# A decoder layer on eight cores: the second norm's row tiles turned by DMA transposes in place of TensorE

**Profiler page.** One profiled execution on the slowest core, in us unless ns is written; L12 is line 12 of the kernel. 1 busy time (PEld: TensorE's weight loads), 2 busy tenths in 40 slices (PEclk: granted clock), 3 DMA queues, 4 the chain that ended last, 5 costly groups with the idle time before them and its releaser, 6 DMA issues.

```text
span 1955.6 us, 31273 instructions; the slowest of 8 cores (1942.7 to 1955.6 us)
## 1 busy us (share of the span) xinstructions
PE 1923.4 (98%) x12272; PEld 1001.7 (51%) x12272; DVE 734.6 (38%) x1416; ACT 371.8 (19%) x871; POOL 175.5 (9%) x201
## 2 busy tenths in 40 slices
PE   7999999999999999999999999999999999999998
PEld 6655565545555555345554545454545454544443
DVE  4446788622222222135115151515151424333236
ACT  3455555411111111123110000010000000000023
POOL 1221320100000010000010000000000000001000
PEclk9999999999999999999999999999999999999999
DMA  8993543635555574927084453535354553626324
GB/s 178 183 163 46 74 55 53 84 50 66 65 66 65 65 108 77 268 32 99 22 129 66 65 79 51 87 44 86 44 86 54 76 71 60 85 46 88 52 63 166
DMA packets 210169, 162.14 MB, mean 83 GB/s; under 512 B 15525, under 2 KB 194407, under 8 KB 206249
## 3 DMA queue, kind: packets, MB, share of 16 engines
q0 software_dynamic: 200448, 123.74, 46.6%
q1 hardware_dynamic: 9578, 36.39, 5.7%
HBM read 273.75 MB, written 14.03 MB: 147 GB/s over the span
## 4 chain that ended last, share of the span: by engine, by line
PE 94%; DMA 4%; ACT 1%; issue 1%; DVE 0%; DVEq 0%; SPq 0%; ACTq 0%; POOL 0%; POOLq 0%
PE psum L561 80%; PE psum L658 11%; DMA arena<-w_o 2%; DMA arena<-w_in 2%; DMA arena<-x_ext 1%; PE psum L743 1%; PE psum L715 1%; PE psum L732 1%; PE psum L870 0%; PE psum L631 0%; ACT arena L1031 0%; DVE arena L1500 0%; ACT arena L943 0%; PE psum L787 0%; PE psum L769 0%
## 5 line engine op out<-in xcount | busy, mean ns | idle before, releaser
L561 PE MATMUL psum<-arena 128*128 128x512 bf16 (+3 forms) x9488 | 1605.8, 332 | 11.4 <-ACT arena L949 6.7
L561 PEld LDWEIGHTS psum<-arena 128*128 128x128 bf16 x9488 | 816.6, 98 | 793.6 <-issue 15.7
L1465 DVE TENSOR_TENSOR arena<-arena,psum 128x512 bf16<-128x512 f32 (+1 forms) x132 | 73.2, 554 | 602.5 <-PE psum L561 602.5
L1475 DVE TENSOR_TENSOR arena<-arena,psum 128x512 f32<-128x512 f32 x360 | 246.3, 687 | 74.2 <-PE psum L561 73.6
L658 PE MATMUL psum<-arena 128*128 128x512 bf16 x1024 | 237.5, 378 | 0.0
L1108 ACT ACTIVATE arena<-psum 128x512 f32<-128x512 f32 (+1 forms) x132 | 64.7, 490 | 885.7 <-PE psum L561 885.7
L658 PEld LDWEIGHTS psum<-arena 128*128 128x128 bf16 x1024 | 95.0, 97 | 98.1
L1399 DVE TENSOR_TENSOR arena<-arena,psum 128x512 f32<-128x512 f32 (+1 forms) x48 | 26.6, 555 | 253.6 <-PE psum L561 253.6
L1076 ACT ACTIVATE arena<-psum 128x512 f32<-128x512 f32 (+1 forms) x96 | 47.1, 490 | 322.0 <-PE psum L561 322.0
L452 POOL DMA_DIRECT2D arena<-w_g x22 | 25.2, 1146 | 708.2 <-PE psum L561 708.2
L452 POOL DMA_DIRECT2D arena<-w_in x38 | 39.5, 1045 | 518.6 <-PE psum L561 333.6
(11 more groups left out here) (141 smaller groups left out, 718.8 us busy)
## 6 DMA issues: line engine op xcount, KB each, us to landing
arena<-w_in POOLq DMA_DIRECT2D x22, 1024.0 KB, 14.5
arena<-w_g POOLq DMA_DIRECT2D x22, 1024.0 KB, 9.3
arena<-w_u POOLq DMA_DIRECT2D x22, 1024.0 KB, 13.9
arena<-w_d POOLq DMA_DIRECT2D x22, 1024.0 KB, 8.1
arena<-x_ext SPq DMA_DIRECT2D x19, 1024.0 KB, 13.6
arena<-w_in POOLq DMA_DIRECT2D x16, 768.0 KB, 10.7
arena<-w_o POOLq DMA_DIRECT2D x8, 1024.0 KB, 32.6
y<-arena SPq DMA_DIRECT2D x8, 1024.0 KB, 3.9
```

Of the source, the lines that this page charges most:

```text
L561: ins = e.matmul(out, lhsT=l, rhs=r, start=(k == 0), stop=(k == last))
L1465: e.tensor_tensor(out=guT[j % 2][:, mi, r0:r0 + w], in0=sgl[it % NSG][:, 0:w], in1=bank((gate_bank[it] + 1) % 8)[:, 0:w], op=ALU.mult).the ...
L1475: e.tensor_tensor(out=hs, in0=hs, in1=bank(down_bank[g]), op=ALU.add).then_inc(v_dn, 1)
```

**Starting point.**

| What | Value |
|---|---|
| time, median of 3 runs | 1958.02 us (1957.59 to 1960.28) |
| time of the profiled execution | 1957.14 us |
| its span on the slowest core, core 7 | 1955.6 us (all cores 1942.7 to 1955.6) |
| mean granted TensorE clock, core 7 | 0.995 |
| busy: TensorE matmul / VectorE / ScalarE / GpSimd | 98% / 38% / 19% / 9% |
| chain that ended last, by engine | PE 94%, DMA 4%, ACT 1%, issue 1% |
| transposes of the second norm on TensorE (L870) | x144, 9.5 us busy |
| copies of the turned tiles: ScalarE (L1095) / VectorE (L1432) | 9.1 us / 6.2 us busy |

**Computes.**

```python
h = x + merged @ w_o
hn = rms_norm(h, g_ffn)                      # the second norm
h = h + (jax.nn.silu(hn @ w_gate) * (hn @ w_up)) @ w_down
y = rms_norm(h, g_fin)

def rms_norm(x, g):
    xf = x.astype(jnp.float32)
    y = xf * lax.rsqrt(jnp.mean(xf * xf, axis=-1, keepdims=True) + EPS)
    return (y * g.astype(jnp.float32)).astype(x.dtype)
```

**Modification.** SP issues one DMA transpose for each scaled row tile, from `hn_b` straight to the tile's columns of `hnT`, as soon as the tile is scaled. The transposes on TensorE, their PSUM banks and both copies are gone. TensorE waits for the transposes of tiles 0 to 3, 4 to 7 and 8 ahead of the three parts of the first gate block, and VectorE waits, before it scales tile `i` into its buffer, for the transpose of tile `i - 2`. The load of the last norm's `g` follows the nine transposes in SP's order.

```diff
-        m_sq, m_rs, m_xb, m_tp, m_ev0, m_ev1 = (sem("m_" + n) for n in ("sq", "rs", "xb", "tp", "ev0", "ev1"))
+        m_sq, m_rs, m_xb = (sem("m_" + n) for n in ("sq", "rs", "xb"))
+        m_dt = [sem(f"m_dt{i}") for i in range(9)]
...
         for g in range(36):
             place(wo_bank, v_wo, g + 1)
-            if turn_after(g) is not None:
-                place_turn(turn_after(g))
...
-            e.wait_ge(m_xb, 9)
+            for i in range(9):
+                e.wait_ge(m_xb, i + 1)
+                e.dma_start_transpose(out=hnT[:, :, i * 128:(i + 1) * 128], in_=hn_b[i % 2]).then_inc(m_dt[i], 16)
             e.dma_start(out=g_bc, in_=bcast_rows(g_fin, 128)).then_inc(c_g3, 16)
...
-            def turn_rows(r):
-                e.wait_ge(m_xb, r + 1)
-                for h in range(2):
-                    bk = next_bank().bitcast(BF16)
-                    for c in range(8):
-                        ins = e.transpose(out=bk[:, c * 128:(c + 1) * 128], in_=hn_b[r % 2][:, (8 * h + c) * 128:(8 * h + c + 1) * 128], identity=ident_b)
-                ins.then_inc(m_tp, 1)
...
-                if turn_after(g) is not None:
-                    turn_rows(turn_after(g))
...
                     if j == 0 and mi == 0:
 
-                        e.wait_ge(m_ev0, min(9, 4 * gi + 4))
-                        e.wait_ge(m_ev1, min(9, 4 * gi + 4))
+                        for i in range(4 * gi, min(9, 4 * gi + 4)):
+                            e.wait_ge(m_dt[i], 16)
...
-                    if j == 0 and it < 3:
-                        turn_rows(6 + it)
...
-            def evict2(i):
-                e.wait_ge(m_tp, i + 1)
-                e.activation(out=hnT[:, 0:8, i * 128:(i + 1) * 128], in_=bank16(turn_bank[i]).rearrange("p (c t) -> p c t", c=8),
-                             func=AF.Identity).then_inc(m_ev0, 1)
...
                 if i >= 2:
-                    e.wait_ge(m_tp, i - 1)
+                    e.wait_ge(m_dt[i - 2], 16)
                 e.scalar_tensor_tensor(out=hn_b[i % 2], in0=h_acc[:, i, :], scalar=stat[:, 16 + i:17 + i], in1=g_bc,
                                        op0=ALU.mult, op1=ALU.mult).then_inc(m_xb, 1)
-
-            def evict2(i):
-                e.wait_ge(m_tp, i + 1)
-                e.tensor_copy(out=hnT[:, 8:16, i * 128:(i + 1) * 128],
-                              in_=bank16((turn_bank[i] + 1) % 8).rearrange("p (c t) -> p c t", c=8)).then_inc(m_ev1, 1)
...
-                        e.wait_ge(m_tp, 9)
+                        e.wait_ge(m_dt[7], 16)
```

More of the change, by code:

```diff
@@ L287, in build @@
         NT2 = 36 * (NJ - 2)
-        bank_read, gate_bank, down_bank, turn_bank, wo_bank = [], [], [], [], []
+        bank_read, gate_bank, down_bank, wo_bank = [], [], [], []
         WO_ORDER = [(i, nb) for nb in range(4) for i in range(5)] + [(i, nb) for nb in range(4) for i in range(5, 9)]
-        def turn_after(g):
-            return {23 + 2 * r: r for r in range(5)}.get(g, 5 if g == 35 else None)
         def place(where, read, count):
@@ L297, in place @@
             bank_read.append((read, count))
-        def place_turn(r):
-            place(turn_bank, m_ev0, r + 1)
-            bank_read.append((m_ev1, r + 1))
         for g in range(36):
             place(wo_bank, v_wo, g + 1)
-            if turn_after(g) is not None:
-                place_turn(turn_after(g))
         for kind, j in PHASES[:-2]:
@@ L311, in build @@
                     bank_read.append((v_gu, 12 * j + n + 1))
-                    if j == 0 and n < 3:
-                        place_turn(6 + n)
                 else:
@@ L1117, in _ @@
                 square2(20 + b)
-                if b % 2 == 1 and 3 <= b < 13:
-                    evict2((b - 3) // 2)
             root2(7)
-            evict2(5)
             root2(8)
@@ L1125, in _ @@
                 gate(it)
-                if it < 3:
-                    evict2(6 + it)
             def sums(i):
@@ L1466, in products @@
                                     op=ALU.mult).then_inc(v_gu, 1)
[L1467 to L1470, removed]
+                    if j == 0 and n == 0:
+                        scale2(8)
             def into_rows(g, i, nb):
```

**After the run.** New time over old: 0.9954, so close to no change.

| | before | after |
|---|---|---|
| time, median | 1959.08 us | 1949.52 us |
| ratio after to before | | 0.9954, 95% interval 0.9941 to 0.9967 |
| profiled execution / span of its slowest core | 1957.14 / 1955.6 us (core 7) | 1949.52 / 1948.0 us (core 0) |
| first scaled tile to the first gate activation of the second block | 125.80 us, eight cores alike (125.81 on one) | 117.76 us on seven cores (117.77 on one), 118.03 us on core 4 |

What follows compares the result with a forecast made beforehand. TensorE was taken to set the pace without a gap; nine turns of 0.89 us leave its chain, with the DMA transposes hidden and the copies worth nothing: 1958.0 - 8.0 = 1950.0 us, range 1947 to 1982 us.

Steps and rivals of the forecast that it cites:

- the one term that was too small: Nine DMA transposes of 512 KB, one behind the other: 2 to 7 us each, expected hidden.
- The step that left out 9.1 us of ScalarE and 6.2 us of VectorE work: Copies out of PSUM on ScalarE and VectorE: off the chain, so their removal counts for nothing.
- The size of one transpose: DMA transpose of one scaled tile: 2 to 7 us, half of ordinary 1,024 KB DMAs at 3.9 and 13.6 us.
- the bound that it was held against: Ahead of the gate block's second third: eight transposes have 77 us, 9.6 us each, before TensorE waits.
- The wait for a free buffer: Scaled-tile buffers: the third scaling, at 871.42 us, needs the first transpose done, 11 us after its start.
- The way to the other side: Gate block's second third: at 15 us a transpose TensorE waits 43 us, time 1993 us; slower had chance 0.29.

**Why the prediction was right, and the one term that was too small.**

The prediction was 1950.0 us, by 9 x 0.89 = 8.0 us of TensorE time that leaves the chain; measured were 1949.52 us. That the two agree to 0.5 us is in part chance: the kernel before took 1959.08 us and not the 1958.0 us from which the 8.0 us were taken, and the medians differ by 9.6 us.

- **The main cause: TensorE is the chain, and the turns were part of it.** Before the change each group of 16 transposes, which turns one row tile, stood in the chain of waits with 0.89 us, nine times, between matmul groups that follow each other without a gap. With only these TensorE transposes put back beside the DMA transposes, and no copies, the kernel took 1959.96 us against 1960.12 us of the kernel before; the stretch from the first scaled tile to the second gate block went from 117.76 back to 125.80 us. The 8.04 us are the sum of the prediction, to 0.03 us.
- **The copies count for nothing.** The step that left out 9.1 us of ScalarE and 6.2 us of VectorE work was right: the run just named had ScalarE at 363.4 and VectorE at 728.9 us busy, as in the kernel after (363.2 and 728.6 us), and the whole time of the kernel before.
- **The DMA transposes are hidden.** With them taken out altogether, so that the normalized rows are missing from the result, the kernel took 1951.05 us, 0.9959 of before, against 0.9954 with them, and the stretch was 117.76 us both times on seven cores. That they lengthened the weight loads beside them (by the medians from 9.4 to 14.9 us and from 14.6 to 21.5 us) cost nothing, as no engine waited for those loads.
- **The size of one transpose was too small, and the bound that it was held against was not the one that counts.** The prediction took 2 to 7 us, half of what ordinary DMAs of twice the size took. With no load beside it one landed in 4.2 to 4.7 us, but beside the weight loads in 12 to 19 us on the slowest core. The prediction gave the eight transposes that the first two thirds of the first gate block need (tiles 0 to 3, then 4 to 7) 9.6 us each in the mean. They took (935.8 - 860.7) / 8 = 9.4 us, but this holds waits for tiles not yet scaled. Ahead of tile 5 no transpose was under way on any core, so the first five left nothing behind. Tight were tiles 6 and 7 alone, beside two weight loads: from 912.0 to 935.8 us, with the second third at 937.5 us. This left 1.7 us on the slowest core and none on another, where TensorE was held up for 0.27 us. So the forecast came out right with almost none of the room that it reckoned with, and that much of it was luck.
- **The wait for a free buffer cost nothing.** The prediction also had VectorE need a tile's transpose done when it scales the next but one into the same buffer, 11 us after the transpose starts. For two tiles it was not: VectorE waited 6.18 us ahead of tile 4 and 10.97 us ahead of tile 8. On the slowest core TensorE had no wait behind either.
- **The way to the other side was real, but not as described.** It had a wait of 43 us ahead of the second third, from transposes of a steady 15 us, and a time of 1993 us, which lay outside the stated range of 1947 to 1982 us. With each transpose done twice the kernel took 1976.94 us: on the core read, TensorE waited 19.4 us ahead of the first third, for a tile in the middle of the weight loads, and 1.4 us ahead of the second, because the later transposes ran with no load beside them, in 4.2 to 5.4 us. A transpose has no steady price here; the loads beside it set it.
- **What made them long were the loads beside them.** With two weight loads held back until the second third began, the transposes of tiles 5 to 8 landed in 4.3 us in the median, where those of tiles 6 and 7 had taken 16.0 us, at the same time for the whole kernel (1950.95 us). The Trainium skill, page "DMA: Bandwidth & Descriptors", section "Rules for kernel authors", says that DMAs issued from SP, ScalarE and GpSimd run on the same 16 DMA engines and interleave; the 4.3 against 16.0 us agree, though no run here separates the DMA engines from anything else that the two share.
- **The 1.5 us between 9.6 and 8.04 us** lie within the interval of 6.5 to 11.6 us; no run here assigns them to the change. The spans of the slowest cores in the two profiled executions differ by 7.6 us.

**What to carry to other kernels.**

Where TensorE's work stands in the chain without a gap, take its non-matmul work off it and count just its own length there; the copies behind it on other engines were worth nothing here. A DMA that replaces it must be priced beside the transfers that run in that stretch, not alone: here that was 4.3 against 12 to 19 us. A mean over all of them hides where it is tight: look for the last stretch with nothing under way, and follow the transfers from there to the time at which TensorE needs them. That margin (0 to 2.4 us here) is what another load would use up first; holding back two loads that were not yet needed made it 14 to 17 us.

**What was not expected of the hardware.**

- One transpose of a 128x2048 bf16 tile moves as 2,080 packets under 512 B. Alone it moved 187 to 236 GB/s while it ran at full pace, and landed 4.3 us after its issue. The Trainium skill, page "Advanced Engine Details and Errata", section "X-Bar Transpose (TRN2)", expects 350 to 400 GB/s; no transpose here reached that, and the measurement decides.
- A transpose holds SP as well: the issuing instruction took 1.7 to 2.1 us with the DMA engines free and up to 8.9 us beside weight loads on the slowest core, so that SP's next DMA starts later too. Tile 7 was scaled at 916.2 us and its transpose issued at 920.50 us, when the issue of tile 6's ended.
